# Sample routing packed four heads to a pass, routing and expert rows begun in the first score stage, one distance operation a pass, and all gate scatters ahead of the dense loop

## The chip, the core and the metric

The kernel runs on one core of a Trainium2 chip. The metric is the device time of one execution in microseconds (us), read as the median of several runs. The core has TensorE (PE in the profile, with its weight loads as PEld), VectorE (DVE), ScalarE (ACT), GpSimd (POOL) and SyncE (SP), each working through its own instructions in order, and 16 DMA engines that all queues share.

## What is computed

One layer over 1024 prompt tokens and 32 sample tokens, all in float32: two attention branches, a gated merge, a layer norm giving `h`, and then a feed-forward part (PEER) that picks experts token by token. The change is in that last part:

```python
q = (xb @ peer_wq).reshape(PEER_BLOCK, PEER_HEADS, 2, PEER_HALF)          # 8 heads, two halves
s = einsum('thcd,hckd->thck', q, peer_sub_keys)                           # 128 scores a half
s1, i1 = top_k(s[:, :, 0], 16);  s2, i2 = top_k(s[:, :, 1], 16)
cand_s = s1[..., :, None] + s2[..., None, :];  cand_i = i1 * 128 + i2     # pairs of keys
top_s, top_pos = top_k(cand_s, 16);  experts = take(cand_i, top_pos)      # 16 of 16384 experts
g = softmax(top_s)
act = gelu(einsum('thkd,td->thk', peer_u[experts], xb))
out = einsum('thk,thkd->td', g * act, peer_v[experts])
y = layer_norm(ALPHA * h + out)
```

## The kernel before, in words

Tokens stand in tiles of 128: prompt tiles 0 to 7, and the 32 sample tokens as a ninth (SAMPLE). The foreground walks three groups, (0, 1, SAMPLE), (2, 3, 4) and (5, 6, 7), through six stages each: project, stick, mla_project, mla, merge, scores. After them comes one dense stage. Every stage is a block that all engines leave together, POOL too, so a stage lasts as long as its last engine.

Experts are computed in two ways. Tiles 1, 2 and 3 are dense: in the dense stage PE multiplies them with all 16384 experts in 128 iterations of 128 experts. SP loads for an iteration a block of key columns (512 KB, line 1757), a block of value rows (512 KB, line 1770) and the gates of these experts (192 KB, line 1765) from `gates_by_expert` in HBM. The second half of an iteration (line 1798) runs 20 iterations behind the first (line 1809). The gates are put into `gates_by_expert` by scatters, indirect DMAs that POOL issues one by one (line 454): 16 for each tile and head, 384 in all. Before SP issues the first gate load, it waits until all 384 have landed, and whatever SP issues after it, key columns too, is queued behind that wait.

The other tiles (0, SAMPLE, 4, 5, 6, 7) are gathered: a row is one of 16 places of one head of a tile, 672 rows in all. For a row POOL issues an indirect DMA (line 431) that brings an 8 KB expert row for each of 128 tokens into one of nine ring places; DVE multiplies it with `h` and sums (line 574), ACT takes gelu and the gate (lines 531, 537), and DVE adds the weighted second half to the sum four rows later (line 586), which frees the place. The 32 sample tokens stand four times over on the 128 partitions, each copy taking four of a head's 16 experts, so that 16 rows serve four heads; routing takes one route for each head all the same.

Which expert a row fetches is found by routing: for each tile and head (a route) POOL loads the scores that the scores stage has stored in HBM (line 407), DVE runs 12 small steps (`stage`, lines 646 to 676), and ACT the softmax and the index (lines 467 to 487). There are 72 routes before: eight each for nine tiles.

Rows and routing steps are background work, spread by hand over the stages. `SHARES` holds for each stage: its rows, how many rows go together, its routes (as heads), and how many scatters it may issue. `lay_out` turns that into a list of events, which DVE and ACT run between their foreground instructions (`bg.dve(part)`, `bg.act(part)`, ACT one step behind), and POOL one after the other in that order. `lay_out_loads` places the score loads, the loads of `h` and the scatters among the events; nothing of a group is loaded before the next group begins (`opened`). The sums of the table are: 275 rows, 48 routes and 345 scatters ahead of the dense stage, and the rest, 414 row steps, 24 routes and 39 scatters, in it.

## Time and profile before

| what | value |
|---|---|
| median of 3 runs (lowest, highest) | 3517.1 us (3508.93, 3527.14) |
| span of the profiled execution | 3512.8 us |
| ends of group 0, of group 1, of group 2, of the dense stage | about 438, 1152, 1958 and 3512.8 us |
| busy share PE, DVE, ACT, POOL | 85%, 69%, 35%, 45% |
| moved by DMA | 1098.51 MB |

The profile gives no other time of that execution than its span. A stretch of time in the rows below is a stage, from the release of the engines to the next release; the dense stage is cut at 2118 (where PE does its first second half) and at 3340 us (its last first half). In a row of stretches stand, for each engine, its busy time and its number of instructions, then the granted clock of TensorE as a share of full speed, the mean busy share of the DMA engines, and what they moved in GB/s.

### The profile page before, as it was taken

Reading aid. Unit: us, or ns where it says so; the run is one execution under the profiler, and the core shown is the slowest. Engines: PE = TensorE matmul, PEld = TensorE weight load, DVE = VectorE, ACT = ScalarE, POOL = GpSimd, SP = SyncE. Lnnn points to the kernel's source line nnn. Section 1 sums busy time; section 2 is a strip of 40 time slices with the busy share of each in tenths; the row PEclk is TensorE's granted clock in tenths of the full one; section 3 lists DMA queues with packets and bytes.
Section 4 is the critical chain, followed back from the end, with each engine's and each line's share of the span. In section 5 each row is a group of like instructions: output and inputs, shape, how many; then the busy total and the mean of one; then the engine's idle time right before and its main releaser. Section 6 shows DMA issues by size and latency. Waiting matters only on the chain. (4 is left out here: it accounts for less than half of the span.)

```text
span 3512.8 us, 36200 instructions
## 1 busy us (share of the span) xinstructions
PE 2979.5 (85%) x10191; PEld 1650.8 (47%) x10191; DVE 2437.9 (69%) x5110; ACT 1219.7 (35%) x3224; POOL 1569.2 (45%) x1186
## 2 busy tenths in 40 slices
PE   8989999775789896776799858999989999989994
PEld 5754745442445454434445534444444444444431
DVE  0122069887686878877696638878778778788878
ACT  0241234665533436765642212222222222222211
POOL 0000035667663288868766763333333333333321
PEclk9988999896899998887899979999999999999997
DMA  4675589667799997676699979999999999999996
GB/s 146 215 256 178 174 330 405 209 196 210 234 342 360 322 379 219 173 203 199 200 360 377 322 239 390 410 399 399 401 399 406 398 398 408 383 410 405 412 381 261
DMA packets 375912, 1098.51 MB, mean 313 GB/s; under 512 B 91712, under 2 KB 210208, under 8 KB 289568
## 3 DMA queue, kind: packets, MB, share of 16 engines
q0 software_dynamic: 165072, 751.05, 57.5%
q1 hardware_dynamic: 176800, 303.85, 24.6%
q10 hardware_dynamic: 33840, 41.30, 3.3%
q8 instruction: 82, 1.34, 0.1%
q14 instruction: 118, 0.97, 0.1%
HBM read 1031.97 MB, written 63.02 MB: 312 GB/s over the span
## 5 line engine op out<-in xcount | busy, mean ns | idle before, releaser
L431 POOL DMA_INDIRECT expert_rows<-in_experts,picked_index x640 | 780.9, 1220 | 1256.1 <-DVE ff_sum L586 1126.5
L586 DVE SCALAR_TENSOR_TENSOR ff_sum<-expert_rows,coefficients,ff_sum 128x1024 f32<-128x1024 f32 x672 | 860.2, 1280 | 163.1 <-ACT coefficients L537 162.0
L574 DVE SCALAR_TENSOR_TENSOR expert_rows<-expert_rows,h_tile 128x1024 f32<-128x1024 f32 x672 | 818.8, 1218 | 196.1 <-DMA expert_rows<-in_experts,picked_index 176.3
L1809 PE MATMUL dense_act_ps<-dense_hT,key_columns 128*128 128x384 f32 x2048 | 709.4, 502 | 140.7 <-DMA key_columns<-in_key_columns 116.8
L454 POOL DMA_INDIRECT gates_by_expert<-dense_gate,gate_address x384 | 681.4, 1774 | 146.6 <-issue 114.2
L1798 PE MATMUL dense_out_ps<-dense_value_rows,dense_weights 128*128 128x512 f32 x1536 | 681.1, 595 | 10.0 <-DVE dense_weights L1876 7.8
L1809 PEld LDWEIGHTS dense_act_ps<-dense_hT,key_columns 128*128 128x128 f32 x2048 | 392.7, 195 | 474.3 <-DMA key_columns<-in_key_columns 183.6
L1798 PEld LDWEIGHTS dense_out_ps<-dense_value_rows,dense_weights 128*128 128x128 f32 x1536 | 292.9, 191 | 357.6 <-issue 318.8
L842 PE MATMUL proj_ps<-xT,w_in_block 128*128 128x384 f32 (+1 forms) x1392 | 419.1, 464 | 28.8 <-PEq L1612 15.6
L842 PEld LDWEIGHTS proj_ps<-xT,w_in_block 128*128 128x128 f32 x1392 | 266.1, 192 | 180.8 <-issue 33.9
L1843 ACT ACTIVATE dense_weights<-dense_act_ps 128x384 f32<-128x384 f32 x128 | 62.5, 489 | 773.4 <-PE dense_act_ps L1809 769.4
L531 ACT ACTIVATE activated<-dots 128x1 f32<-128x1 f32 (+1 forms) x631 | 124.4, 197 | 518.8 <-DVE expert_rows L574 479.1
L1668 PE MATMUL peer_q_ps<-hT,wq_half 128*128 128x384 f32 (+1 forms) x768 | 240.9, 474 | 15.1 <-DMA wq_half<-in_peer_wq 6.9
L1668 PEld LDWEIGHTS peer_q_ps<-hT,wq_half 128*128 128x128 f32 x768 | 149.3, 197 | 97.8 <-issue 16.6
L537 ACT ACTIVATE coefficients<-activated,expert_gate 128x1 f32<-128x1 f32 x640 | 184.1, 294 | 20.2 <-ACT activated L531 0.9
L378 ACT ACT_TABLE_LOAD x110 | 141.1, 1283 | 143.0 <-DVE top_scores L663 54.3
L407 POOL DMA_DIRECT2D expert_scores<-peer_scores x72 | 67.4, 936 | 206.5 <-POOLq L1612 206.4
L1296 PE MATMUL score_ps<-mla_kT,mla_qT 96*128 96x512 f32 (+4 forms) x208 | 107.1, 638 | 39.4 <-PEq L1071 39.4
L1313 PE MATMUL mla_ps_turned<-identity,probs 128*128 128x128 f32 (+2 forms) x312 | 65.1, 326 | 83.7 <-ACT probsT L1352 78.4
L1525 PE MATMUL out_ps<-w_out,mergedT 128*128 128x512 f32 (+1 forms) x288 | 127.6, 593 | 0.0
L1048 DVE SCALAR_TENSOR_TENSOR softplus<-log_weight_ps,abs_exp_ln 128x512 f32<-128x512 f32 (+2 forms) x78 | 50.8, 651 | 104.0 <-ACT abs_exp_ln L1024 101.1
L531 ACT ACT_TABLE_LOAD x90 | 115.5, 1283 | 18.6 <-DVE expert_rows L574 15.8
(192 smaller groups left out, 2957.6 us busy)
## 6 DMA issues: line engine op xcount, KB each, us to landing
key_columns<-in_key_columns SPq DMA_DIRECT2D x128, 512.0 KB
dense_value_rows<-in_experts SPq DMA_DIRECT2D x128, 512.0 KB
gates_by_expert<-zeros POOLq DMA_DIRECT2D x12, 2048.0 KB, 21.9
wq_half<-in_peer_wq SPq DMA_DIRECT2D x48, 512.0 KB
dense_gates<-gates_by_expert SPq DMA_DIRECT2D x128, 192.0 KB
w_in_block<-in_w_in ACTq DMA_DIRECT2D x18, 1024.0 KB
w_in_block<-in_w_in SPq DMA_DIRECT2D x18, 1024.0 KB
w_out<-in_w_out SPq DMA_DIRECT2D x24, 512.0 KB, 7.2
```

The lines of the kernel that those rows point to most:

```text
L378: act.preload_act_table_set(EXP_LN)
L431: pool.indirect_dma_start(to, None, self.a["experts"], bass.IndirectOffsetOnAxis(ap=index[:, k:k + 1], axis=0)).then_inc(self.got[p % self ...
L454: pool.indirect_dma_start(self.a["gates_by_expert"], bass.IndirectOffsetOnAxis(ap=self.flat[i][:, k:k + 1], axis=0), self.dgate[i][:, k:k ...
L531: act.activation(self.gel[:, k:k + m], self.dots[:, k:k + m], ACT.Gelu).then_inc(self.gelud, m)
L537: act.activation(self.coef[:, c:c + 1], self.gel[:, c:c + 1], ACT.Identity, scale=gate[:, c:c + 1]).then_inc(self.weighed, 1)
L574: dve.scalar_tensor_tensor(place, place, 1.0, self.h[n % 2][:], ALU.mult, ALU.mult, accum_out=self.dots[:, s % TOPK:s % TOPK + 1]).then_in ...
L586: dve.scalar_tensor_tensor(total, self.ring[:, p % self.RING, D:2 * D], self.coef[:, y % TOPK:y % TOPK + 1], total, ALU.mult, ALU.add).the ...
L842: mm = nc.tensor.matmul(out[:, 0:W], w[b % 2][:, k, col:col + P], xT[:, k, :], start=(k == 0), stop=(k == KC - 1))
L1525: mm = nc.tensor.matmul(ps[2 * n + c][0:r, :], f["mergedT"][:, k, at:at + r], w_out[:, k, 512 * c:512 * (c + 1)], start=(k == 0), stop=(k ...
L1668: mm = nc.tensor.matmul(qp[2 * (h % 2) + c][:, 0:W], wq[h % 4][k // 4][:, k % 4, PKEYS * c:PKEYS * (c + 1)], f["hT"][:, k, :], start=(k == ...
L1798: mm = nc.tensor.matmul(out[d][:, 512 * half:512 * (half + 1)], w[e % AB][:, P * d:P * (d + 1)], vals[e % VB][:, 512 * half:512 * (half + ...
L1809: mm = nc.tensor.matmul(up[it % 2][:, 0:W], keys[it % KB][:, k, :], hTd[:, k, :], start=(k == 0), stop=(k == KC - 1))
```

## The change

The sample's scores are no longer made four times over: its 32 tokens' scores of four heads are stored side by side into one 128-row tile in HBM, and one route finds the experts of four heads at once. Sample routes fall from eight to two, all routes from 72 to 66. In each route, the two distance operations over 272 elements become one over 544, with a layout of `key_distances` and `picked` to match.

`SHARES` has a new line for the scores stage of group 0: 8 rows, 6 routes, up to 8 scatters, from its third unit on. Group 1's six stages hold 44, 24, 8, 22, 22, 27 rows (42, 18, 6, 18, 17, 27 before) and 7, 2, 1, 2, 0, 3 routes (9, 5, 1, 4, 2, 3). Group 2's hold 39, 28, 7, 25, 16, 28 rows (40, 26, 7, 25, 20, 29) and 8, 5, 1, 5, 2, 3 routes (9, 6, 2, 5, 2, 0). The dense stage is left with 391 row steps and 21 routes. The scatters that `lay_out_loads` places come to 4 in group 0's scores stage, 45, 24, 10, 24, 20, 6 in group 1 (11, 38, 16, 34, 24, 5 before), 55, 60, 20, 56, 34, 26 in group 2 (45, 58, 20, 50, 22, 22) and none in the dense stage (39). In the scores stages of groups 1 and 2 the routes are held until 35% of the stage's rows have been placed, and they may then take scores that the same stage stores; `load_h` gets a wait for the stored `h`.

```diff
-    STAGE_OPS = (2, 4, 2, 4, 1, 2, 1, 3, 2, 1, 1, 1)
+    STAGE_OPS = (2, 4, 2, 4, 1, 2, 1, 3, 1, 1, 1, 1)
...
+        ((0, "scores"), 8, 1, 6, 8),
...
-        ((3, "dense"), 1000, 1, 24, 112),
+        ((3, "dense"), 1000, 1, 21, 112),
     )
+    OWN_AFTER = 0.35
...
-        self.routes = [*ahead(0, 1), *heads(SAMPLE), *ahead(4, 2, 3), *heads(5), *heads(6), *heads(7)]
+        self.routes = [*ahead(0, 1), (SAMPLE, 0), (SAMPLE, 4), *heads(4, 2, 3), *heads(5), *heads(6), *heads(7)]
...
+            held = row + int(self.OWN_AFTER * rows) if block[1] == "scores" and block[0] else row
...
-                if row == end or quantum < due or (routed - quantum) * rows > (end - row) * quanta:
+                if row == end or quantum < due or (row >= held and (routed - quantum) * (end - held) > (end - row) * quanta):
...
-        opened = {g: next(k for k, (block, _, _) in enumerate(points) if block[0] > g) for g in range(len(GROUPS))}
+        opened = {g: next(k for k, (block, _, e) in enumerate(points)
+                          if block[0] > g or (block == (g, "scores") and (g == 0 or e[0] == "route"))) for g in range(len(GROUPS))}
...
+        pool.wait_ge(self.m["h_stored"][turn], 16 * h_stores(home + 1, turn))
...
         if n == 8:
-            return [v.scalar_tensor_tensor(self.apart[:, x], pos[:].unsqueeze(2).broadcast_to([P, TOPK, TOPK + 1]), 7,
-                                           self.keyed[:, x, :].unsqueeze(1).broadcast_to([P, TOPK, TOPK + 1]),
-                                           ALU.logical_shift_left, ALU.bitwise_xor) for x in range(2)]
+            both = 2 * (TOPK + 1)
+            return [v.scalar_tensor_tensor(self.apart[:].rearrange("p k x j -> p k (x j)"), pos[:].unsqueeze(2).broadcast_to([P, TOPK, both]), 7,
+                                           self.keyed[:].rearrange("p x j -> p (x j)").unsqueeze(1).broadcast_to([P, TOPK, both]),
+                                           ALU.logical_shift_left, ALU.bitwise_xor)]
...
+        lead = T if g.n == 0 else 0
+        part = lambda n: max(0.0, (n + 1 - lead) / (units - lead))
+
+        def kept_at(t, h):
+            if t == SAMPLE:
+                return a["peer_scores"][SAMPLE * HEADS + h // 4 * 4][NEW * (h % 4):NEW * (h % 4 + 1), :]
+            return a["peer_scores"][t * HEADS + h]
...
-                        nc.scalar.copy(stage[n % SB][:], scp[n % 4][:, 0:2 * PKEYS]).then_inc(kept, 1)
+                        nc.scalar.copy(stage[n % SB][0:r, :], scp[n % 4][0:r, 0:2 * PKEYS]).then_inc(kept, 1)
                         act.wait_ge(kept, n + 1)
-                        act.dma_start(a["peer_scores"][g.tiles[x] * HEADS + h - 1], stage[n % SB][:]).then_inc(sc_out[n % SB], 16)
-                        bg.act((n + 1) / units)
+                        act.dma_start(kept_at(t, h - 1), stage[n % SB][0:r, :]).then_inc(sc_out[n % SB], 16)
+                        bg.act(part(n))
```

How this moves instructions shows at three places. The first is POOL where the dense stage begins; before, the list reads as follows, `gates_by_expert` being a scatter and `expert_rows` a row's gather:

```order
511 L407 DMA expert_scores_70<-peer_scores 128x256
512 L416 DMA h_tile_67<-h_rows 128x1024
513 L431 DMA expert_rows<-in_experts,picked_index_101 128x2048
514 L454 DMA gates_by_expert<-dense_gate_145,gate_address_137 6291456x1
515 L407 DMA expert_scores_71<-peer_scores 128x256
516 L454 DMA gates_by_expert<-dense_gate_145,gate_address_137 6291456x1
517 L431 DMA expert_rows<-in_experts,picked_index_101 128x2048
518 L454 DMA gates_by_expert<-dense_gate_145,gate_address_137 6291456x1 x2
```

The same engine at the same place in the changed kernel:

```order
609 L440 DMA expert_rows<-in_experts,picked_index_102 128x2048
610 L413 DMA expert_scores_70<-peer_scores 128x256
611 L440 DMA expert_rows<-in_experts,picked_index_102 128x2048
612 L440 DMA expert_rows<-in_experts,picked_index_103 128x2048 x5
613 L448 DMA out_y<-ff_sum_68 128x1024
614 L440 DMA expert_rows<-in_experts,picked_index_103 128x2048 x11
```

The scatters that stood between the rows are gone from there. The second place is POOL in the scores stage of group 0, where before only a clearing of semaphores stands; in the changed kernel this stands there:

```order
41 L413 DMA expert_scores_70<-peer_scores 128x256
42 L413 DMA expert_scores_71<-peer_scores 128x256
43 L425 DMA h_tile_66<-h_rows 128x1024
44 L425 DMA h_tile_67<-h_rows 32x1024 x4
45 L440 DMA expert_rows<-in_experts,picked_index_84 128x2048 x9
46 L413 DMA expert_scores_70<-peer_scores 128x256
47 L413 DMA expert_scores_71<-peer_scores 128x256
48 L440 DMA expert_rows<-in_experts,picked_index_84 128x2048
49 L463 DMA gates_by_expert<-dense_gate_140,gate_address_132 6291456x1
```

The first loads and row gathers have come here from the start of group 1's project stage. The third place is ACT in that scores stage, between the copies that free PE's buffers (`peer_qT`, `score_stage`), from its eighth unit on, in the changed kernel:

```order
273 L1714 COPY score_stage_2505<-peer_score_ps_3 128x256
274 L1716 DMA peer_scores<-score_stage_2505 128x256
275 L496 CAST picked_index_84<-expert_f 128x16
276 L551 ACTIVATE ff_sum_68<-h_tile_66 128x1024
277 L539 ACT_TABLE_LOAD
278 L539 ACTIVATE activated<-dots 128x1
279 L545 ACTIVATE coefficients<-activated,expert_gate_106 128x1
280 L539 ACTIVATE activated<-dots 128x1
281 L545 ACTIVATE coefficients<-activated,expert_gate_106 128x1
282 L1714 COPY score_stage_2506<-peer_score_ps_0 32x256
283 L1716 DMA peer_scores<-score_stage_2506 32x256
284 L1707 COPY peer_qT_2502<-peer_q_ps_0 128x288
```

Before, the copies stand there one behind the other; now the first row's index, the start of its sum, and two rows' gelu and gate stand between two of them.

## Rows read from the trace of the kernel before

**Rows 1.** Stretches: length; PE, PEld, DVE, ACT, POOL busy; clock, DMA, GB/s.

```profile
360.00:438.00 78.00, 74.67 (x353) 60.44 (x353) 0.00 (x0) 16.91 (x56) 0.00 (x0) 0.98 0.56 183
438.00:634.00 196.00, 180.37 (x532) 100.76 (x532) 153.09 (x422) 74.05 (x199) 83.48 (x73) 0.96 0.97 370
634.00:758.00 124.00, 88.26 (x516) 51.04 (x514) 108.52 (x273) 87.84 (x178) 87.68 (x61) 0.84 0.57 167
758.00:816.00 58.00, 33.60 (x110) 16.29 (x110) 29.78 (x69) 23.90 (x52) 34.35 (x23) 0.78 0.79 227
816.00:925.00 109.00, 71.16 (x352) 42.89 (x352) 86.51 (x237) 72.48 (x174) 83.14 (x55) 0.73 0.65 192
925.00:1034.00 109.00, 96.02 (x268) 49.92 (x269) 81.77 (x167) 46.59 (x98) 69.69 (x46) 0.89 0.95 318
1034.00:1152.00 118.00, 99.02 (x352) 61.94 (x352) 81.34 (x180) 44.35 (x139) 45.77 (x35) 0.90 0.96 357
1152.00:1346.00 194.00, 178.25 (x530) 100.14 (x532) 156.99 (x426) 74.45 (x199) 118.37 (x89) 0.97 0.96 341
1346.00:1533.00 187.00, 139.19 (x876) 80.51 (x875) 155.58 (x366) 139.86 (x277) 151.73 (x102) 0.88 0.62 177
1533.00:1583.00 50.00, 33.60 (x110) 16.27 (x110) 38.49 (x105) 28.70 (x63) 29.23 (x20) 0.82 0.87 245
1583.00:1744.00 161.00, 112.03 (x600) 72.17 (x600) 119.42 (x291) 101.48 (x200) 134.34 (x90) 0.77 0.65 190
1744.00:1849.00 105.00, 91.21 (x268) 47.51 (x268) 88.31 (x175) 45.58 (x91) 62.74 (x41) 0.95 0.97 341
1849.00:1958.00 109.00, 96.53 (x352) 60.82 (x352) 69.68 (x87) 28.53 (x98) 77.68 (x51) 0.94 1.05 383
1958.00:2118.00 160.00, 118.92 (x335) 68.22 (x336) 78.03 (x150) 34.01 (x96) 106.22 (x74) 0.85 0.81 268
2118.00:3340.00 1222.00, 1134.87 (x2996) 568.07 (x2995) 989.98 (x1817) 285.11 (x965) 433.37 (x364) 0.99 1.00 403
```

**Rows 2.** DMA of the dense stage from 2118 to 3340 us.

```profile
DMA packets 96604, 491.88 MB, mean 403 GB/s; under 512 B 10948, under 2 KB 24645, under 8 KB 53671
```

**Rows 3.** Timeline at 2080 us: start, duration, engine, line, [idle before <- releaser].

```profile
2079.53 1.56 POOL L454 DMA_INDIRECT gates_by_expert<-dense_gate,gate_address  x1 [0.30 <-issue]
...
2082.75 0.33 SPq L1765 DMA_DIRECT2D dense_gates<-gates_by_expert  x1
...
2094.93 1.65 PE L1809 MATMUL dense_act_ps<-dense_hT,key_columns 128*128 128x384 f32 x2 [29.73 <-DMA key_columns<-in_key_columns]
```

**Rows 4.** Costliest groups of the page: xcount | busy us, mean ns | idle before.

```profile
L431 POOL DMA_INDIRECT expert_rows<-in_experts,picked_index x640 | 780.9, 1220 | 1256.1 <-DVE ff_sum L586 1126.5
L586 DVE SCALAR_TENSOR_TENSOR ff_sum<-expert_rows,coefficients,ff_sum 128x1024 f32<-128x1024 f32 x672 | 860.2, 1280 | 163.1 <-ACT coefficients L537 162.0
L574 DVE SCALAR_TENSOR_TENSOR expert_rows<-expert_rows,h_tile 128x1024 f32<-128x1024 f32 x672 | 818.8, 1218 | 196.1 <-DMA expert_rows<-in_experts,picked_index 176.3
...
L454 POOL DMA_INDIRECT gates_by_expert<-dense_gate,gate_address x384 | 681.4, 1774 | 146.6 <-issue 114.2
```

**Rows 5.** Timeline of the first route and the first row, from 443 us.

```profile
443.56 0.49 DVE L646 MAX8 best<-expert_scores 128x8 f32<-128x128 f32 x2 [85.22 <-DMA expert_scores<-peer_scores]
...
449.24 0.79 DVE L669 SCALAR_TENSOR_TENSOR key_distances<-pair_position,keyed_index 128x272 uint32<-128x272 uint32 x2
...
450.14 0.72 DVE L673 TENSOR_REDUCE picked<-key_distances 128x32 uint32<-128x544 uint32 x1
...
451.26 0.18 DVE L676 SCALAR_TENSOR_TENSOR expert_f<-picked 128x16 f32<-128x16 uint32 x1
...
470.28 1.22 DVE L574 SCALAR_TENSOR_TENSOR expert_rows<-expert_rows,h_tile 128x1024 f32<-128x1024 f32 x1 [18.85 <-DMA expert_rows<-in_experts,picked_index]
```

**Rows 6.** Waits, 758 to 817 and 1583 to 1744 us: total, times, longest.

```profile
PE score_ps L1296 <- PEq L1071: 22.3, 1, 22.3
...
POOL gates_by_expert L454 <- issue: 17.7, 58, 0.3
```

More of the change, by code:

```diff
@@ L275, in lay_out @@
                 self.count[r, n] = count
-        self.route_of_unit = [self.routes.index((t, h + 3) if t == SAMPLE else (t, h)) for n, t, h in self.units]
+        self.route_of_unit = [self.routes.index((t, h)) for n, t, h in self.units]
         self.dense_routes = [r for r, (t, h) in enumerate(self.routes) if t in DENSE_TILES]
@@ L404, in load_scores @@
             pool.wait_ge(self.fine, self.count[r - 2, 1])
-        stores = [(tile, head) for tiles in GROUPS for head in range(HEADS) for tile in tiles].index((t, h))
-        pool.wait_ge(self.m["scores_stored"][stores % SCORE_STAGES], 16 * (stores // SCORE_STAGES + 1))
+        stores = [(tile, head) for tiles in GROUPS for head in range(HEADS) for tile in tiles]
+        for head in (h,) if t != SAMPLE else (h + 2, h + 3):
+            n = stores.index((t, head))
+            pool.wait_ge(self.m["scores_stored"][n % SCORE_STAGES], 16 * (n // SCORE_STAGES + 1))
         pool.dma_start(self.sc[r % 2][:].rearrange("p c n -> p (c n)"), self.a["peer_scores"][t * HEADS + h]).then_inc(self.sc_in[r % 2], 16)
@@ L414, in load_h @@
         r = rows_of(t)
+        home = next(g for g, tiles in enumerate(GROUPS) if t in tiles)
+        turn = GROUPS[home].index(t) % 2
+        pool.wait_ge(self.m["h_stored"][turn], 16 * h_stores(home + 1, turn))
         for q in range(4 if t == SAMPLE else 1):
@@ L495, in outputs @@
         if t == SAMPLE:
-            packed = slice(4 * (h % 4), 4 * (h % 4) + 4)
-            return [(sample[h // 4][NEW * q:NEW * (q + 1), packed], slice(NEW * q, NEW * (q + 1)), slice(4 * q, 4 * q + 4)) for q in range(4)]
+            return [(sample[h // 4][:], slice(0, P), slice(0, TOPK))]
         return [(plain[self.unit_of(t, h) % self.SLOTS][:], slice(0, P), slice(0, TOPK))]
@@ L1614, in score_experts @@
         i0 = 2 * g.n
-        wide = P * T
         wq = f["wq"]
-        qT = [mem.at(f"peer_qT{i0 + i}", FG + 18432 + 3072 * i, [P, 2, wide]) for i in range(2)]
+        qT = [mem.at(f"peer_qT{i0 + i}", FG + 18432 + 3072 * i, [P, 2, W]) for i in range(2)]
         SB = SCORE_STAGES
@@ L1625, in score_experts @@
         sc_out, stored = m["scores_stored"], HEADS * sum(len(tiles) for tiles in GROUPS[:g.n]) // SB
-        per = 3 if g.sample else 2
-        copies = 2 + 2 * g.sample
         block = s.enter_context(nc.Block(no_gpsimd_drain=True))
         units = HEADS * T
+        lead = T if g.n == 0 else 0
[4 more added lines that the diff above has]
+            return a["peer_scores"][t * HEADS + h]
         @block.sync
```

37 lines of the change are left out of this document (16 added, 21 removed).

## The prediction

> **What bounds the kernel now.** I read the stretches first, one for each stage [rows 1]. The reader should look at the dense stage from 2118 us on: DMA busy 1.00 at 403 GB/s for 1222 us, the second view of DMA says the same [rows 2], while DVE is busy 81% (990 of 1222) and PE 93% (1135 of 1222). So the bulk of the dense stage goes at the pace of DMA, with PE close behind. Its first stretch, 1958 to 2118, is different: 160 us at only 268 GB/s with PE busy 119 us. The timeline there shows why [rows 3]: POOL issues the last scatter at 2079.53, SP can issue its first gate load only at 2082.75, the key columns queue behind it, and PE, out of columns, has waited 29.73 us when it goes on at 2094.93. Until then POOL had been issuing scatters between rows.
>
> Ahead of the dense stage I asked for each stage which engine is last. In several of groups 1 and 2 it is POOL. A scatter keeps POOL 1.774 us and a row 1.220 us [rows 4], and 0.3 us lie before each [rows 6]: 2.07 and 1.52 us. In the mla stage of group 2 (1583 to 1744) POOL's busy 134.3 us and 90 gaps of 0.3 make 161.3 of 161 us; in stick of group 2 (1346 to 1533) 151.7 and 102 gaps make 182 of 187. At the end of mla_project of group 1 PE waits 22.3 us for the release [rows 6], with DVE busy 30 and ACT 24 of 58 us: POOL is what is left. The project stages are PE's (180 and 178 busy of 196 and 194) with DMA near full (370 and 341 GB/s). The scores stage of group 0 (360 to 438) is PE's alone: DVE and POOL are empty there [rows 1].
>
> **The change part by part.** The sum is made against the span, 3512.8 us; the median of the runs is 4.3 us more, and I add the difference found to the median, 3517.1.
>
> Unit prices: a row costs DVE 1.280 + 1.218 + about 0.08 = 2.6 us [rows 4]; a route alone runs from 443.56 to 451.44, 7.9 us of DVE [rows 5]; POOL's prices are above. A row moves 128 x 8 KB = 1.049 MB.
>
> The one distance operation. Two of 272 elements take 0.79 us together, and a reduction over 544 elements takes 0.72 [rows 5]. The new operation should lie near the latter; it can hardly gain more than half the pair nor lose more than as much again, so -0.4 to +0.8 us a route; I take -0.07, some 5 us of DVE over 66 routes, spread over stages, and count it at nothing.
>
> Scores stage of group 0: +30 us. It receives 6 routes (47 us of DVE), 8 dot products and 4 sums (15 us). They can't start at once: in the old place the first row's product came at 470.28, 32 us after the stage began, of which 18.85 us were a wait for the rows' DMA [rows 5]. Now the first scores come about 20 us after 360 (two of eight heads' queries in 75 us of PE), the load takes some 5 more, as from 438 to 443.56, and the index of the first route waits for ACT's eighth unit, near 397, the middle of PE's 75 us; the rows' DMA and the first product then end near 411. From there DVE has about 52 us of work, so the stage ends near 465 rather than 438, and a few waits between DVE and ACT add up to 3. ACT sits in these waits with PE's copies queued behind it, so PE can't finish ahead: 78 becomes 108. Bounds: if all DVE work were hidden after 397 the stage would grow by 15; if each route paid an extra exchange with ACT of 2.5 us, by 45.
>
> Group 1: -43 us. It loses 9 routes and gains 19 rows; scatters are 129 for 128 but stand elsewhere. Project (196) loses its start-up hole and 2 routes: DVE's work is now 44 x 2.6 + 7 x 7.9 = 170 us and PE's busy 180, so I take 187, -9. Stick (124): POOL's list goes from 18 rows, 38 scatters and 5 loads (112 us at the prices above, with 1.2 us a load) to 24, 24 and 2 (89); DVE gains 6 rows and loses 3 routes, 108.5 to 100 us; I take 115, -9. Mla_project (58): 10 scatters for 16 relieve POOL by 12 us, 2 rows cost it 3, a wait at its start goes with the shorter list before it: 45, where ACT and DVE stand, -13. Mla (109): POOL from 102 to 84, DVE from 86.5 to 80: -10. Merge gains 5 rows (5 MB, with DMA busy 0.95) and loses 2 routes: -2. Scores: 0. Bounds: -60 if POOL set these stages alone, -15 if only mla_project shortens.
>
> Group 2: +29 us. Project (194) loses a route and a row: -6. The next three (398 us together) are POOL's: 8 more scatters planned, one or two carried over from project, 2 more rows, one load less: +19. Merge (105): 12 more scatters and 4 rows fewer are +19 on POOL, busy 63 and 41 gaps there, so most fits in: +8. Scores (109): 3 routes put 24 us on DVE (70 busy); group 1's scores stage with 27 rows and 3 routes lasted 118 [rows 1]: +8. Bounds: 0 if POOL's waits swallow the scatters, +60 if each costs its full 2.07 us at the end of its stage.
>
> Dense stage, first stretch: -42 us. No scatter is left in it, so POOL issues a row every 1.5 us as asked, and SP's wait is over at once. What comes due next is PE's own 119 busy us (160 - 119 = 41) and DMA: 160 us at 268 GB/s are 106 us at 403. I take 118. Bounds: -25 if only the 29.73 us wait goes, less the delay that it hid, and -54 if DMA alone set it.
>
> Dense stage, the rest: -46 us. 23 rows fewer are 24.1 MB, less 2 of them in the first stretch: 22 MB, and 3 routes' scores and two tiles of `h` are another 1.4 MB; 23 MB at 403 GB/s [rows 2] are 57 us. PE has 87 us of slack over the 1222, so it can follow, but not all of it is where the gain falls; I take 46, bounds -30 and -57. The Trainium skill (DMA: Bandwidth & Descriptors, section on the anatomy of one DMA, gpsimd path) gives a transfer's variable part as bytes over 436 GB/s; by that the same 23 MB would be 53 us, and nothing else here would move.
>
> Sum: 30 - 43 + 29 - 42 - 46 = -72 us: 3441 us of span, 3445 us against the median. About 17.6 us (0.5%) is what a measurement of this kernel can tell from no change.
>
> **The rivals.** (a) The early stages of group 1 don't shorten, because the attention chains between PE, ACT and DVE and not POOL set stick and mla: PE's clock of 0.73 to 0.84 there [rows 1] speaks for waits within the foreground, the sum of POOL's list (112 of 124) against it. Only project and mla_project gain, -22: -51, 3466.
>
> (b) The first dense iterations stay slow though the scatters are gone, since ACT takes rows in order between two gelus of the dense part, and rows come no faster than before. Against it: PE ran without such pauses until its columns ended. The stretch gives 8 instead of 42: -38, 3479.
>
> (c) More than I count is hidden: the scores stage of group 0 grows by 15, group 2 by 5 only. -111, 3406.
>
> (d) Slower than before: POOL is the bound in all of group 2. Of 90 instructions in mla none found it idle [rows 1, 6], and the change asks it for 34 scatters more between 1152 and 1958. If these pay in full, they are 70 us, to which the three routes add 24 in the last scores stage; rows behind scatters come late, so group 0's scores stage and group 1 give +45 and -10; and the backlog reaches over the release into the dense stage, where SP waits as before and only the 57 us of bytes less the 7 of PE's nearness are won. -10 + 45 + 94 - 50 = +79: 3596. It decides from the point at which POOL's list of a stage is longer than the stage; by the lists above that holds for the middle of group 2, but not for project, merge and scores.
>
> (e) The scatters moved into project of group 1 run beside a DVE that is busy 153 of 196 us, and each waits there for one of its operations to end, 1.28 us [rows 4]: 34 of them are 44 us if none of it is hidden: -28, 3489. Against it: one at 2079.53, when the kernel stood, took 1.56 us [rows 3], the mean of all 384 is 1.774, so what runs beside them has cost them 0.2 us. A rule of the Trainium skill points this way: SBUF — State Buffer, in the section on its two separate sides, says that GpSimd can't write its DMAs' descriptors while DVE holds the port pair that they share, and is blocked for the whole operation. By that rule scatters and rows beside DVE would stall; no row here shows more than those 0.2 us.
>
> That the packing of the sample does not do what it says would show as 72 score loads instead of 66; nothing in the order of instructions points to it.
>
> **How the numbers follow.** Forecast 0.64, (a) 0.12, (b) 0.08, (c) 0.09, (d) 0.04, (e) 0.03. The range has to reach (a), (b), (e) and most of (c): the separate bounds (+-15, +-22, +-30, +-12, +-13) in squares make about +-44 around 3445, so 3395 to 3490, which leaves out (d) and the ends of others. Faster by over 0.5% needs less than 3499.5: all cases but (d), less the upper tail of (a), (b) and (e): 0.90. Within 0.5%: 0.06. Slower: 0.04.
>
> **What would show it.** Right: in the profile after, the dense stage's first twenty iterations at close to 400 GB/s with no wait of PE for key columns of more than 10 us; the dense stage shorter by 75 to 100 us; group 0's scores stage 95 to 123 us with ACT waiting for DVE's products in it; mla_project of group 1 at 45; stick to mla of group 2 a little longer, with POOL without waits. Wrong: a dense stage that loses under 60 us (then DMA was not its bound, or something else holds the first iterations); a scores stage of group 0 over 125 us; stages of group 2 that grow by over 60 together.

## The result

| kernel | median of its runs (us) | ratio to the kernel before, 95% interval |
|---|---|---|
| before, in the same rounds | 3521.4 | |
| changed | 3496.6 (3489.0 to 3503.5, 5 runs) | 0.9936 [0.9916, 0.9956] |

The change makes the kernel faster, by 0.64% by the ratio; the medians differ by 25 us. The forecast was 72 us, and its range ended at 3490: the time lies above it. The profiled executions differ by less, 3512.8 to 3499.1 us of span, and the stages below add up to that difference. A stage's length here is the time from one release of the engines to the next.

| stage | before | after | change | forecast |
|---|---|---|---|---|
| group 0 scores | 77.9 | 116.2 | +38.3 | +30 |
| group 1 project | 196.0 | 195.6 | -0.4 | -9 |
| group 1 stick | 124.2 | 125.8 | +1.6 | -9 |
| group 1 mla_project | 58.8 | 55.4 | -3.4 | -13 |
| group 1 mla | 108.8 | 108.4 | -0.4 | -10 |
| group 1 merge and scores | 226.6 | 224.9 | -1.7 | -2 |
| group 2 project | 193.7 | 184.4 | -9.3 | -6 |
| group 2 stick to mla | 398.4 | 397.6 | -0.8 | +19 |
| group 2 merge | 104.8 | 107.0 | +2.2 | +8 |
| group 2 scores | 109.7 | 126.2 | +16.5 | +8 |
| dense, first halves 0 to 20 | 154.6 | 115.1 | -39.5 | -42 |
| dense, first halves 20 to 127 | 1222.4 | 1214.3 | -8.1 | -46, with the next line |
| dense, the rest to the end | 177.0 | 168.0 | -9.0 | |

The stretches of the changed kernel, with the columns of [rows 1], from the scores stage of group 0 on; the last two answer to the last two there:

```profile
360.00:476.00 116.00, 82.39 (x352) 63.69 (x352) 53.32 (x212) 41.76 (x110) 26.86 (x29) 0.82 0.73 252
476.00:672.00 196.00, 177.93 (x530) 100.06 (x530) 149.52 (x359) 65.34 (x185) 137.91 (x96) 0.96 0.98 351
672.00:798.00 126.00, 86.70 (x516) 50.34 (x516) 102.96 (x190) 91.24 (x170) 75.00 (x51) 0.84 0.61 203
798.00:853.00 55.00, 32.46 (x110) 15.81 (x110) 34.13 (x74) 24.76 (x56) 23.69 (x17) 0.80 0.81 248
853.00:961.00 108.00, 72.93 (x352) 43.95 (x352) 83.39 (x181) 71.60 (x152) 73.14 (x50) 0.72 0.73 244
...
1371.00:1559.00 188.00, 141.59 (x876) 80.29 (x876) 153.49 (x334) 141.57 (x274) 147.45 (x97) 0.87 0.58 172
...
1604.00:1768.00 164.00, 110.56 (x600) 69.66 (x600) 119.61 (x286) 100.69 (x199) 137.36 (x92) 0.80 0.62 179
...
1875.00:2001.00 126.00, 97.73 (x352) 61.83 (x352) 86.57 (x184) 41.97 (x127) 89.94 (x60) 0.88 0.95 322
2001.00:2117.00 116.00, 107.83 (x321) 62.69 (x322) 85.32 (x151) 27.44 (x91) 41.10 (x39) 0.95 1.02 413
2117.00:3331.00 1214.00, 1139.29 (x2996) 571.82 (x2997) 901.09 (x1628) 263.47 (x900) 415.20 (x333) 0.98 0.96 383
```

Three things are to be seen. The first dense stretch runs at 413 GB/s for 268 before: that part went as forecast. The long one, 2117 to 3331, is hardly shorter though rows were taken out of it, and its rate fell from 403 to 383 GB/s: DMA was given less to do, and PE's pace hardly followed. And in stick of group 1 POOL's busy time fell from 87.7 to 75.0 us while the stage didn't shrink.

How far single figures of the table can be trusted shows in four kernels of the experiments below whose dense loop holds the same rows and loads from iteration 20 on (scatters back, fewer gelus, scatters out of project, two distance operations): their first halves 20 to 127 took 1196 to 1207 us, and the two last lines of the table together came to -23 to -33 us instead of -17. So differences of some 10 us in this stage are not read as an effect.

The steady dense loop, in the timeline of the changed kernel (start, duration, engine, line, [idle before <- releaser]):

```profile
2607.62 0.43 SPq L1765 DMA_DIRECT2D key_columns<-in_key_columns  x1
...
2608.33 5.43 PE L1817 MATMUL dense_act_ps<-dense_hT,key_columns 128*128 128x384 f32 x16 [1.11 <-DMA key_columns<-in_key_columns]
...
2613.80 0.49 ACT L1851 ACTIVATE dense_weights<-dense_act_ps 128x384 f32<-128x384 f32 x1 [8.73 <-PE dense_act_ps L1817]
...
2618.99 5.43 PE L1817 MATMUL dense_act_ps<-dense_hT,key_columns 128*128 128x384 f32 x16
...
2624.45 0.49 ACT L1851 ACTIVATE dense_weights<-dense_act_ps 128x384 f32<-128x384 f32 x1 [6.01 <-PE dense_act_ps L1817]
...
2625.58 1.28 DVE L594 SCALAR_TENSOR_TENSOR ff_sum<-expert_rows,coefficients,ff_sum 128x1024 f32<-128x1024 f32 x1 [3.62 <-ACT coefficients L545]
...
2627.64 1.18 POOL L440 DMA_INDIRECT expert_rows<-in_experts,picked_index  x1 [6.07 <-DVE ff_sum L594]
```

The block of key columns that SP issues at 2607.62 is the one that PE needs at 2618.99, 11.4 us later, and 11.5 is the median over the loop (11.7 before): SP runs about one iteration ahead. At 2608.33 PE starts with a wait for such a block. In 61 of the 108 first halves from 20 to 127 PE waits so, in both kernels, and there it starts 11.9 us (median) after the block was asked for: so long the block took to land. POOL's own transfers of half a megabyte, three in the DMA issues of 2130 to 3200 us, took about as long (the last number is the median us from issue to landing):

```profile
out_y<-ff_sum POOLq DMA_DIRECT2D x2, 512.0 KB, 12.4
h_tile<-h_rows POOLq DMA_DIRECT2D x1, 512.0 KB, 10.9
```

So a round of ask, land and compute closes on itself: where PE waits, the iteration takes what its key block takes to land. Behind PE the wait goes on: ACT stands at its gelu for PE (8.73 and 6.01 us), the rows' coefficients are queued behind that gelu, DVE waits 3.62 us for them, and POOL asks for the next row 6.07 us late.

### The profile page after: what moved, and what is told of

Its sections match the earlier page's. It is cut to its first block and busy times, and to the rows that moved or that the text cites. A ratio compares the mean times of both kernels' runs of the same rounds, so it can differ in the third digit from the quotient of the medians.

```text
span 3499.1 us, 35749 instructions
## 1 busy us (share of the span) xinstructions
PE 2980.8 (85%) x10191; PEld 1650.5 (47%) x10191; DVE 2390.0 (68%) x4846; ACT 1200.4 (34%) x3120; POOL 1588.7 (45%) x1180
## 5 line engine op out<-in xcount | busy, mean ns | idle before, releaser
L463 POOL DMA_INDIRECT gates_by_expert<-dense_gate,gate_address x384 | 691.8, 1802 | 158.6 <-issue 113.6
L1681 PE MATMUL peer_q_ps<-hT,wq_half 128*128 128x384 f32 (+1 forms) x768 | 241.9, 476 | 20.2 <-DMA wq_half<-in_peer_wq 11.5
L413 POOL DMA_DIRECT2D expert_scores<-peer_scores x66 | 58.2, 882 | 162.5 <-DMA peer_scores<-score_stage 161.9
```

The costliest lines, as they stand in the source:

```text
L463: pool.indirect_dma_start(self.a["gates_by_expert"], bass.IndirectOffsetOnAxis(ap=self.flat[i][:, k:k + 1], axis=0), self.dgate[i][:, k:k ...
L1681: mm = nc.tensor.matmul(qp[2 * (h % 2) + c][:, 0:W], wq[h % 4][k // 4][:, k % 4, PKEYS * c:PKEYS * (c + 1)], f["hT"][:, k, :], start=(k == ...
```

## The experiments

**Key columns earlier, on both kernels.** If that round sets the pace, asking earlier must help, and by far more than taking rows out.

```diff
-                if 2 <= it < ET:
-                    if it >= KB:
-                        sp.wait_ge(filled, it - KB + 1)
-                    sp.dma_start(keys[it % KB][:], a["key_columns"][it]).then_inc(keys_in[it % KB], 16)
+                k = it + 2
+                if k < ET:
+                    if k >= KB:
+                        sp.wait_ge(filled, k - KB + 1)
+                    sp.dma_start(keys[k % KB][:], a["key_columns"][k]).then_inc(keys_in[k % KB], 16)
```

> The changed kernel with one edit: SP issues the key columns of an iteration two iterations earlier in its list, ahead of the waits for the second half (five buffers allow it). Theory L (latency): in iterations 20 to 127 of the dense loop SP issues an iteration's key columns only when PE ends a second half, some 11.4 us before PE needs them, and what sets the pace is how long 512 KB take to land beside the gathers, not the bytes. Then the 1214 us from iteration 20 to 127 fall to between 1120 and 1170 (465 MB at 403 GB/s are 1153, PE alone 107 x 10.3 = 1102), and the kernel gains 40 to 90 us on the changed kernel. Theory B (bytes or PE): no change over 8 us. Theory C (ACT's rows hold the dense gelu, PE waits for that): no change over 8 us.

> The kernel before with the same edit of SP's list. Theory L: its loop moved 492 MB at 402 GB/s from iteration 20 to 127, so the bytes are due next almost at once: it gains 0 to 25 us. Theory B: no change over 8 us. If it gains as much as the changed kernel (over 40 us), the DMA engines were not full before either, and 402 GB/s was the pace of the loop and not its limit.

Measured in the same rounds: the changed kernel with it 3425.5 us, 0.9732 [0.9712, 0.9752]; the kernel before with it 3484.2, 0.9894 [0.9875, 0.9914]. The lead of a key block before its use rose in the changed kernel from 11.5 to 30.4 us (medians), and first halves 20 to 127 went from 1214 to 1139 us after, from 1222 to 1187 before. Theory L had allowed the kernel before 0 to 25 us, and it gained 35 in this loop: its 403 GB/s were not the limit either. The steady stretch of the changed kernel with the edit:

```profile
2112.00:3251.00 1139.00, 1117.54 (x2998) 569.25 (x2997) 912.34 (x1632) 279.98 (x907) 370.05 (x334) 0.99 1.01 409
```

and of the kernel before with it:

```profile
2115.00:3302.00 1187.00, 1129.90 (x3000) 575.20 (x2999) 974.37 (x1776) 294.94 (x955) 405.75 (x359) 0.98 1.01 410
```

Now both run at the same 409 to 410 GB/s, so now it is bytes that set both, and they differ by 48 us: the term that the prediction had at 46. The waits of 2120 to 3220 us (total, times, longest) show where the gain came from. In the kernel before PE waits for key columns

```profile
PE dense_act_ps L1809 <- DMA key_columns<-in_key_columns: 79.2, 51, 6.8
```

and in the changed kernel

```profile
ACT dense_weights L1851 <- PE dense_act_ps L1817: 739.0, 95, 14.7
...
DVE ff_sum L594 <- ACT coefficients L545: 186.1, 48, 19.1
...
PE dense_act_ps L1817 <- DMA key_columns<-in_key_columns: 66.9, 50, 2.9
```

and in the same kernel with the earlier keys:

```profile
ACT dense_weights L1852 <- PE dense_act_ps L1818: 212.0, 52, 8.0
DVE expert_rows L582 <- DMA expert_rows<-in_experts,picked_index: 200.6, 197, 5.7
...
PE dense_act_ps L1818 <- DMA key_columns<-in_key_columns: 4.6, 7, 1.0
```

PE's wait for key columns is all but gone, ACT's wait for PE falls to less than a third, and DVE now waits for the rows themselves. With the earlier keys on both sides the whole change is worth 3484.2 - 3425.5 = 59 us, not 25.

**Scatters back in the dense loop.** The changed kernel with 39 scatters in the dense stage, as before:

```diff
-        ((2, "merge"), 16, 1, 2, 34), ((2, "scores"), 28, 1, 3, 30),
+        ((2, "merge"), 16, 1, 2, 21), ((2, "scores"), 28, 1, 3, 0),
```

> The changed kernel with the last 39 scatters put back into the dense loop (the shares of merge and scores of group 2 cut to 21 and 0), nothing else. Theory: the first 20 iterations go from 115 us back to 150 to 155, merge and scores of group 2 lose 0 to 15 us, so the kernel loses 20 to 40 us. Rival: the first 20 iterations were quickened by the rows and routes moved, not by the scatters: they stay under 125 us, and the kernel changes by less than 10 us.

3522.1 us, 1.0013 [1.0001, 1.0026]. First halves 0 to 20 take 159.8 us again (115.1), and group 2's scores stage 116.4 (126.2). Emptying the dense loop of scatters brings 44.7 there and costs 9.8 in that scores stage; by the ratios it is worth 27 us in all, and without it nothing is left of the change's gain. The profiled executions differ by 12 us only, partly because first halves 20 to 127 took 1196 us in this one for 1214.

**No scatters at all**, on the kernel before, to see which stages POOL sets:

```diff
-            for r, k in self.scatter_at.get((self.block, i), []):
-                self.scatter(pool, r, k)
```

> The kernel before without its 384 scatters and the waits for them, so the gates of the dense tiles stay zero. Theory P of the prediction (POOL ends stick, mla_project and mla of groups 1 and 2): from the lists, stick of group 1 124 to about 110, mla_project 59 to 43, mla 109 to 97, stick, mla_project and mla of group 2 together 398 to under 350. Rival F (the chains of PE, ACT and DVE set stick and mla, POOL only happened to end with them): stick and mla change by under 5 us each, only the mla_project stages shorten by 8 to 15 each. The first 20 dense iterations fall from 155 to about 115 by both.

3455.2 us, one run. Stick of group 1 takes 122.4 us for 124.2, mla 108.2 for 108.8, stick and mla of group 2 187.1 for 187.1 and 159.2 for 161.0, although POOL's work there has all but gone (stick of group 1, columns as above; [rows 1] has 87.68 us on POOL):

```profile
634.00:758.00 124.00, 87.17 (x485) 51.37 (x483) 105.00 (x268) 90.87 (x185) 23.00 (x23) 0.77 0.44 159
```

Only mla_project of group 1 falls, 58.8 to 42.1, and the first dense stretch, to 104.8; the project stages of groups 1 and 2 even came out 8 and 6 us longer in this one run. In the kernel before POOL's list does not set stick and mla.

**No background at all**, on the changed kernel: what the foreground takes alone.

```diff
     def dve(self, part):
+        return
...
     def act(self, part):
+        return
...
     def pool(self):
+        return
```

> The changed kernel without all background work: no routing, no rows, no scatters, so the gathered tiles' feed-forward sums are left out. It gives each stage's length with PE, ACT and DVE on the foreground alone. Theory F (attention chains of the foreground set stick, mla_project and mla): stick of group 1 115 to 124, mla of group 1 100 to 108, stick and mla of group 2 180 to 187 and 150 to 160; project, merge and scores fall to PE's time, near 180, 92 and 78 to 100. Theory POOL (the background's list sets them, as the prediction had it): stick of group 1 under 105, mla under 95, stick of group 2 under 160. Dense loop: PE's own pace, about 10.3 us an iteration, 1105 us for iterations 20 to 127 against 1214.

2969.2 us. Stick and mla of group 1:

```profile
618.00:696.00 78.00, 70.81 (x491) 42.76 (x492) 34.99 (x55) 51.47 (x99) 0.00 (x0) 0.98 0.02 3
736.00:796.00 60.00, 52.02 (x361) 32.49 (x359) 18.82 (x48) 36.82 (x87) 0.00 (x0) 0.96 0.17 49
```

So the foreground alone needs 78 and 60 us of the 126 and 108, far less than the 115 and 100 at least that theory F asked for: it falls. The lengths are those that the other theory asked for, so the rest is the background's after all; but by the run before it is not the scatters' part of it. First halves 20 to 127 of the dense stage take 1103 us, which is PE's own pace.

**Fewer gelus.** Of stick's 91 us of ACT in the changed kernel, 23 table loads of 1.283 us are 29.5. Taking rows four at a time halves the changes between tables:

```diff
-((1, "stick"), 24, 2, 2, 24)  ...  ((1, "mla"), 22, 2, 2, 24)
+((1, "stick"), 24, 4, 2, 24)  ...  ((1, "mla"), 22, 4, 2, 24)
```

and so in group 2.

> The changed kernel with the rows of stick and mla of groups 1 and 2 taken four at a time instead of two, which halves the gelus and with them the loads of ACT's tables there (23 loads of 1.28 us in stick of group 1 now, none where no background runs). Theory T (stick and mla are longer than the foreground alone, 126 for 78 and 108 for 60 us, by what rows put on ACT in the chain between PE, ACT and DVE): stick of group 1 -8 to -15, mla of group 1 -5 to -12, stick and mla of group 2 -8 to -15 each. Theory V (DVE's row work in the same chain sets them, ACT waits anyway): each within 3 us or longer, since four rows in a row hold DVE for 10 us at a time.

3511.3 us, 0.9983 [0.9967, 0.9999]: 17 us slower than the changed kernel by the ratios. ACT lost 46 table loads, 59 us of work, and stick grew all the same, from 125.8 to 130.2 in group 1 and from 188.6 to 202.7 in group 2; mla stayed in group 1 and took 2 us more in group 2. Theory T falls. As theory V has it, four rows in a row hold DVE longer between two foreground steps: PE's waits for DVE in stick of group 1 grew from 37 to 42 us. The largest of them, in the changed kernel and in this one (total, times, longest):

```profile
PE log_weight_ps L961 <- DVE softplus L1057: 15.5, 7, 3.4
...
PE log_weight_ps L961 <- DVE softplus L1057: 31.5, 5, 6.8
```

**Half the rows in stick of group 1**, routes and scatters as they were:

```diff
-((1, "stick"), 24, 2, 2, 24)
+((1, "stick"), 12, 2, 2, 24)
```

> The changed kernel with 12 rows in stick of group 1 instead of 24, the 12 others left to the dense loop; routes and scatters there as they were. Theory V (the stage is the foreground's 78 us, lengthened by what rows put on DVE, 2.6 us each, in the chain PE, ACT, DVE): 24 to 31 us less, stick at 95 to 102, and the dense loop +2 to +6. Rival C (stick's length comes from waits that one background step causes anyhow: fewer rows change little): less than 10 us less. Rival S (POOL's scatters and loads after all): less than 5 us, since POOL's list keeps its 24 scatters.

```profile
673.00:771.00 98.00, 78.12 (x514) 46.14 (x516) 73.04 (x152) 73.97 (x141) 56.40 (x39) 0.88 0.48 142
```

Stick took 97.4 us, 28.4 less, 2.4 us a row, where a row puts 2.6 us on DVE. Theory V holds: the stage is a chain through PE, ACT and DVE, and a row costs it nearly as much as the row's DVE work. PE's waits for DVE fell with the rows, from 37 us to 17; without background they are 5. No run took DVE's part of the rows away and left ACT's, so how much of the 2.4 us is ACT's stays open. The dense stage, with the 12 rows more, took 1494.0 us for 1497.5, and the whole kernel 3475.3 in one run.

**Scatters out of project of group 1.**

```diff
-((1, "project"), 44, 1, 7, 44), ((1, "stick"), 24, 2, 2, 24),  ...  ((1, "mla"), 22, 2, 2, 24)
+((1, "project"), 44, 1, 7, 16), ((1, "stick"), 24, 2, 2, 38),  ...  ((1, "mla"), 22, 2, 2, 38)
```

> The changed kernel with 28 of the 45 scatters of project of group 1 moved on to stick and mla of that group (17, 37, 10, 39 instead of 45, 24, 10, 24). Theory P1 (the scatters make POOL the last engine of that project, 15 us behind PE, while the attention chain sets stick and mla whatever POOL has to do): project 195.6 to about 182, stick and mla within 2 us, 10 to 14 us faster in all. Theory Z (project is set by PE and DMA, and POOL only finishes late because rows come late): project within 3 us, stick or mla 5 longer, no gain.

3487.1 us, 0.9923 [0.9904, 0.9941], 5 us below the changed kernel by the ratios, within both intervals. Project falls to 184.7 us (195.6), stick stays (126.2), and mla grows to 124.7 (108.4). Project and mla:

```profile
477.00:662.00 185.00, 180.01 (x536) 101.02 (x536) 148.24 (x359) 65.96 (x185) 90.57 (x68) 0.98 0.98 364
839.00:963.00 124.00, 75.34 (x353) 46.29 (x352) 83.83 (x181) 71.82 (x152) 99.48 (x66) 0.67 0.75 232
```

In project PE is now busy 180 of 185. In mla POOL issues 41 scatters and 24 rows, two of each left over from the stage before. Its 99.5 us of work, 64 gaps of 0.3 and 5.3 us of waiting for an earlier scatter to land are 124 of the 124.7 us, more than the 108 that the stage had, and POOL ends last: here its list decides. Theory P1 was right on project and stick and wrong on mla.

**The early start undone.** Nothing of the background in the scores stage of group 0; 18 rows more in the dense loop, no scatter there:

```diff
-        ((0, "scores"), 8, 1, 6, 8),
-        ((1, "project"), 44, 1, 7, 44), ((1, "stick"), 24, 2, 2, 24), ((1, "mla_project"), 8, 1, 1, 10), ((1, "mla"), 22, 2, 2, 24),
-        ((1, "merge"), 22, 1, 0, 20), ((1, "scores"), 27, 1, 3, 16),
+        ((1, "project"), 42, 1, 9, 20), ((1, "stick"), 18, 2, 4, 38), ((1, "mla_project"), 8, 1, 1, 16), ((1, "mla"), 20, 2, 3, 34),
+        ((1, "merge"), 22, 1, 1, 28), ((1, "scores"), 27, 1, 3, 16),
```

> The changed kernel without the early start: nothing of the background in the scores stage of group 0, whose 6 routes go back to group 1 (9, 4, 1, 3, 1, 3 routes) and whose rows, 18 fewer ahead of the dense loop in all, go to the dense loop; scatters all ahead of the dense loop still. Theory B (dense pays for bytes): scores stage of group 0 -38, group 1 within 5, dense +47 (18 rows of 1.049 MB at 403 GB/s): 10 us slower than the changed kernel. Theory L (the dense loop goes at the pace of a key block that is asked for one iteration ahead, so a row more or less moves it little: 27 fewer took 8 us off): dense +3 to +10, so 25 to 32 us faster than the changed kernel, about 3468, ratio to the kernel before near 0.985.

3476.2 us, 0.9893 [0.9877, 0.9910], below the changed kernel's interval: 15 us faster than it by the ratios, where theory L asked for 25 to 32 and theory B for 10 slower. The scores stage took 80.0 us (116.2), the stages of group 1 together 14 us more, where theory L had at most 5: as much as merge alone grew (119.8 for 105.2), in which POOL issues 30 scatters for 19 and ends last. The dense stage took 1497.4 for 1497.5; against 1486 to 1497 in the kernels with the changed kernel's dense loop, eighteen rows, 19 MB, cost it 0 to 11 us, far from the 47 of their bytes.

**The early start undone, with earlier keys.** The same with the edit of the first experiment.

> The changed kernel without the early start (as in the run after_late) and with SP asking for a block of key columns two iterations ahead instead of one (as in the run after_keys2). Theory L (the lead of the key blocks decides whether the dense loop pays for rows): with the longer lead the 18 rows that are back in the dense loop now cost their bytes, 18 x 1.049 MB at 403 GB/s = 47 us less what PE's pace hides, so dense +25 to +47 against after_keys2, scores stage of group 0 -36, group 1 within 15: total within 20 of after_keys2 (3425), and the 20 us by which after_late beat the changed kernel are gone. Rival R (rows in the dense loop are cheap whatever the lead): dense within 8 of after_keys2, total about 3400.

3444.4 us, 0.9790 [0.9774, 0.9806], against 0.9732 with the early start. Its steady stretch:

```profile
2079.00:3256.00 1177.00, 1128.40 (x2997) 571.46 (x2996) 948.31 (x1679) 289.45 (x936) 388.02 (x348) 0.99 1.01 410
```

The dense stage takes 1466.1 us for 1418.2: the same 18 rows now cost 48 us, their bytes at 403 GB/s being 47. Which is better, early or late, is turned round by the lead of the keys.

**The scores stage of group 2 relieved**: 8 rows and no route for 28 and 3, the rest to the dense loop.

```diff
-((2, "scores"), 28, 1, 3, 30),
-        ((3, "dense"), 1000, 1, 21, 112),
+((2, "scores"), 8, 1, 0, 30),
+        ((3, "dense"), 1000, 1, 24, 112),
```

> The changed kernel with the scores stage of group 2 relieved: 8 rows and no routes instead of 28 and 3, its 26 scatters kept; 20 rows and 3 routes more in the dense loop. Theory B (dense pays for bytes): scores stage 126 to 108, dense +52: 34 us slower than the changed kernel. Theory L (one key block ahead sets the pace): scores stage -18, dense +4 to +12 plus a few us for three routes in the first iterations: 0 to 14 us faster than the changed kernel.

3480.1 us, 0.9905 [0.9889, 0.9922], 11 us faster than the changed kernel by the ratios. The stage took 99.4 us (126.2), 27 us less where both theories had 18, and the dense stage 1502.5 (1497.5), as theory L has it.

**Two distance operations again**, all else left (layouts and counts as before).

```diff
-            return [v.scalar_tensor_tensor(self.apart[:].rearrange("p k x j -> p k (x j)"), ...
+            return [v.scalar_tensor_tensor(self.apart[:, x], ... for x in range(2)]
```

> The changed kernel with two distance operations over 272 elements a route as before, all else left. By the durations in the two traces (436 ns each before, 723 ns for the one after) a route loses 0.15 us of DVE with one operation, 10 us over 66 routes, all of it beside waits of DVE except in scores of group 0 and project: total within 5 us of the changed kernel, stages within 2 us. Rival: one instruction less in a chain of small dependent ones saves a fixed step each time and the total grows by 10 us or more.

3501.9 us, 0.9947 [0.9931, 0.9964]: 4 us above the changed kernel by the ratios, within both intervals. The group of the distance operation in the changed kernel (xcount | busy us, mean ns | idle before):

```profile
L678 DVE SCALAR_TENSOR_TENSOR key_distances<-pair_position,keyed_index 128x544 uint32<-128x544 uint32 x66 | 47.7, 723 | 4.0 <-DVE keyed_index L675 0.5
```

and in the kernel before:

```profile
L669 DVE SCALAR_TENSOR_TENSOR key_distances<-pair_position,keyed_index 128x272 uint32<-128x272 uint32 x144 | 57.0, 436 | 4.6
```

One takes 0.72 us for two at 0.87: 0.15 us a route, which the time does not show.

**A version that beats both.** Keys asked for three iterations earlier, and group 1's scatters spread by what the stages can hide:

```diff
-                if 2 <= it < ET:
+                for k in (2, 3) if it == 0 else (it + 3,):
...
-((1, "project"), 44, 1, 7, 44), ((1, "stick"), 24, 2, 2, 24),  ...  ((1, "mla"), 22, 2, 2, 24)
+((1, "project"), 44, 1, 7, 26), ((1, "stick"), 24, 2, 2, 37),  ...  ((1, "mla"), 22, 2, 2, 31)
```

> The changed kernel with SP asking for key columns three iterations ahead (two in after_keys2) and with the scatters of group 1 spread so that POOL ends with the others: 26, 38, 10, 31 in project, stick, mla_project and mla (45, 24, 10, 24 in the changed kernel; 39 in mla were too many). Theory: project of group 1 about 185 for 200, stick and mla within 3, so 3425 becomes 3412 from the stages; if a key block's landing still holds PE at two iterations ahead, the dense loop loses another 10 to 40 us; if bytes set it by now (iterations 20 to 127 in 1139 us), it stays within 8.

3407.3 us, 0.9681 [0.9660, 0.9702]. Project of group 1 took 181.8 us. In mla, 114.1, POOL still ends last: 86.5 us of work, 17.0 of gaps and 10.7 of waiting for earlier scatters to land fill it, so 31 scatters are a few too many. First halves 20 to 127 took 1136.3 for 1138.7: the third iteration of lead adds nothing, bytes set the loop.

Of the parts of the change, the packing of the sample's scores and the holding back of routes in the scores stages have no run of their own.

## Why the prediction was wrong, and where it was right

Two steps failed: the reading of what bounds the dense loop, and that of what sets the stages of group 1. They leave 29 and 39 us of the forecast out; group 2 gave 20 back, and the scores stage of group 0 and the first dense iterations took 8 and 2. The prediction's own sign of being wrong came: in the profiled execution the dense stage lost 57 us, under the 60 that it had named.

**Dense loop, the rest: -46 forecast, -8 measured, and -9 behind it.** The step that failed is the first reading: DMA busy 1.00 at 403 GB/s [rows 1, 2] was taken for the bound, so bytes taken away were counted as time. With rows out, DMA went down to 383 GB/s and the period nearly stayed; with keys earlier the kernel before itself went from 403 to 410. What set the pace was the landing of the key block, asked for one iteration ahead; that is shown by both runs with earlier keys, and by 18, 12 and 20 rows more in the dense stage costing 0, -3 and 5 us, or up to 11 us more than that against the other kernels with this loop, where their bytes are 47, 31 and 52. The size of the term was right for a loop that is set by bytes: 48 measured there. The slack of 87 us that was granted to PE was also read from a busy time that is not its floor: alone PE takes 1103 us. Why a key block takes 11 to 12 us to land even when DMA has slack is not settled. That it queues behind gathers already asked for is argued only; no run changed the number of ring places.

**Group 1: -43 forecast, -4 measured.** This is the largest part of the error. The failing step is that POOL's list sets stick, mla_project and mla. It does so only in mla_project. In stick and mla the sum of the list (112 of 124 us) was near the stage without setting it: without scatters the stage stays, and with 12 rows fewer stick falls by 2.4 us a row. Six rows more and three routes fewer are 15.6 us of DVE more and 23.7 less, and stick came out 1.6 longer; merely counting DVE would have it shorter, so the swap did not pay as its DVE time says, and this part has no run of its own.

In mla_project, -3.4 for -13, POOL's list did get shorter, 34.4 us of work to 23.7, but a list is not only its work: a row's request waits until DVE has freed a ring place, and this wait grew. Before and after (total, times, longest):

```profile
POOL expert_rows L431 <- DVE ff_sum L586: 14.2, 1, 14.2
...
POOL expert_rows L440 <- DVE ff_sum L594: 24.3, 3, 18.6
```

Project did not gain its 9 us because of 45 scatters for 11: with 17 it takes 184.7. POOL was the last engine there. The release that ends the stage (`PEq L701`) came 4.76 us after the end of POOL's last instruction and 16.33 us after that of PE's, as the idle times before their first instructions of stick show:

```profile
671.87 1.59 POOL L463 DMA_INDIRECT gates_by_expert<-dense_gate,gate_address  x1 [4.76 <-POOLq L701]
671.90 0.58 PE L945 MATMUL log_weight_ps<-sb_qT,sb_kT 64*128 64x128 f32 x2 [16.33 <-PEq L701]
```

**Rival (a)** named the outcome of stick and mla, but its cause, the foreground's chains alone, is wrong too: these take 78 and 60 us. Project and mla_project, which it let gain 22 us, gained 4.

**Scores stage of group 0: +30 forecast, +38 measured**, within its bounds of 15 to 45. The path was the one described. The first score load, the first route, the first row's request and its product:

```profile
383.81 0.57 POOL L413 DMA_DIRECT2D expert_scores<-peer_scores  x1 [150.27 <-DMA peer_scores<-score_stage]
389.45 0.49 DVE L654 MAX8 best<-expert_scores 128x8 f32<-128x128 f32 x2 [30.76 <-DMA expert_scores<-peer_scores]
...
405.48 1.03 POOL L440 DMA_INDIRECT expert_rows<-in_experts,picked_index  x1 [9.00 <-issue]
...
410.99 1.22 DVE L582 SCALAR_TENSOR_TENSOR expert_rows<-expert_rows,h_tile 128x1024 f32<-128x1024 f32 x1 [13.74 <-DMA expert_rows<-in_experts,picked_index]
```

The product at 410.99 was forecast for 411; behind it DVE and ACT needed 65 us instead of 54. What was mis-sized is the waits between them, counted at 3 us: ACT waited 29.1 us for DVE's products. PE's granted clock fell with its gaps, from near its 2.4 GHz (0.98), where it was busy 40.4 of 44 us, to the 1.2 GHz level (0.50) at the end, where it did nothing:

```profile
376.00:420.00 44.00, 40.35 (x189) 31.69 (x188) 12.06 (x54) 12.00 (x31) 14.46 (x18) 0.98 0.88 306
420.00:460.00 40.00, 26.12 (x108) 19.66 (x107) 27.35 (x112) 19.61 (x52) 6.54 (x6) 0.76 0.53 197
460.00:476.00 16.00, 0.00 (x0) 0.00 (x0) 13.90 (x48) 8.94 (x24) 5.86 (x5) 0.50 0.59 190
```

Over the stage it was 0.82 for 0.98, and the same matmuls took 82.4 us for 74.7.

**Dense loop, first 20: -42 forecast, -39.5 measured.** Right, and by its own steps: SP's wait is gone, the rate is 413 GB/s, and PE's longest wait for key columns there is 4.5 us. Rival (b) is out. It carries the whole net gain, by the run with the scatters put back.

**Group 2: +29 forecast, +9 measured.** Stick to mla absorbed their scatters, as the lower bound had it. In the kernel before POOL is not their bound: without any scatter stick stays and mla gives 2 us. In mla of the changed kernel it has become so: POOL's 137.4 us of work and 86 gaps of 0.3 are 163 of its 164 us, POOL waits for nothing else there, and the stage is 3 us longer. The scores stage cost +16.5 for +8: without its 26 scatters it takes 116.4, and with them but with 8 rows and no route 99.4. Rival (d) did not come, but its threshold did: in this mla, and further in mla of group 1 with 39 scatters.

**Rival (e), scatters dearer beside a busy DVE.** The 384 scatters of the changed kernel together:

```profile
L463 POOL DMA_INDIRECT gates_by_expert<-dense_gate,gate_address x384 | 691.8, 1802 | 158.6 <-issue 113.6
```

One takes 1.802 us on the mean for 1.774 [rows 4], and the 45 in project of group 1, beside a DVE busy 149.5 of 196 us, 1.826. So they don't each wait out an operation of DVE of 1.28 us. The median is 1.615 and the longest 2.66 us: some are held up, and no run shows by what. The rule of the Trainium skill that spoke for this rival (SBUF — State Buffer, its two separate sides) does not show in these scatters; the page says it of DVE operations in a 2-port perf mode, and no row here tells whether these are.

## What to carry to other kernels

A DMA share of 1.00 does not say that a loop is set by bytes: look how far ahead each block is asked for, and whether that lead equals one period; if so, ask earlier first, for until then moving bytes out of the loop buys little and moving work into earlier stages costs. A list that is nearly as long as its stage need not set it: the slope (take half of it away) tells, a sum doesn't. And the same edit, starting background work earlier, was 15 us too dear or 20 us well spent, depending on that one lead; so measure a schedule again after the bound has moved.

## What was not expected of the hardware

- Blocks of half a megabyte took 11 to 12 us to land beside the gathers, at a mean DMA share of 0.96, and a loop whose DMA read 1.00 at 403 GB/s still had 35 us of 1222 to give.
- With rows taken by four, ACT had 59 us less of table loads, and stick came out longer, not shorter.
- The clock granted to PE in stick of group 1, as a mean of its two levels, was 0.98 without background, where PE was busy 70.8 of 78 us, 0.84 with it (86.7 of 126) and 0.88 with half the rows (78.1 of 98).
